# Separate records for the last half tile, state copies on ScalarE, empty places in a queue of small matmuls, and an earlier norm in a diffusion backbone step

**Trace summary.** The page is one execution under the profiler, slowest core; times in us unless marked ns, Lnnn a source line. Parts: engine busy times, 40 slices in busy tenths (PEclk is TensorE's granted clock), DMA queues, the critical chain, the costliest instruction groups (busy, mean ns, idle before and its releaser), DMA issues.

```text
span 1369.0 us, 22039 instructions; the slowest of 8 cores (1358.6 to 1369.0 us)
## 1 busy us (share of the span) xinstructions
PE 1238.8 (90%) x7570; PEld 644.4 (47%) x7570; DVE 744.7 (54%) x1255; ACT 553.7 (40%) x831; POOL 155.7 (11%) x248
## 2 busy tenths in 40 slices
PE   1587789899899999997999989898999999999994
PEld 1232467654344444443455656655434444444443
DVE  3276233346466556663565646464664566655655
ACT  1487589846311221112474545453552111122132
POOL 3154000000000000000004232332000000000000
PEclk9988999999999999998999999999999999999998
DMA  9903513403451355546211222314135233232013
GB/s 180 245 10 58 112 33 74 83 1 78 112 92 32 73 97 108 94 91 105 50 32 30 79 43 66 77 33 89 36 62 106 49 62 55 39 62 48 15 62 123
DMA packets 20700, 99.18 MB, mean 72 GB/s; under 512 B 3184, under 2 KB 6256, under 8 KB 10992
## 3 DMA queue, kind: packets, MB, share of 16 engines
q0 software_dynamic: 11696, 75.01, 30.5%
q1 hardware_dynamic: 8896, 22.77, 4.8%
HBM read 161.24 MB, written 11.53 MB: 126 GB/s over the span
## 4 chain that ended last, share of the span: by engine, by line
PE 77%; DVE 7%; DMA 6%; ACT 5%; issue 4%; POOL 1%; DVEq 0%; ACTq 0%; SPq 0%; POOLq 0%
PE ps L296 76%; ACT arena L307 3%; DMA xT<-xin 2%; DMA wsl<-wqkv 2%; DVE arena L311 1%; ACT hT L307 1%; DVE tmr L311 1%; PE ps L299 1%; DMA nv<-arena 1%; DVE xT L320 1%; DMA wsl<-w 1%; DVE rsr L311 1%; DVE smallt L1225 1%; ACT rsr L307 0%; DVE arena L320 0%
## 5 line engine op out<-in xcount | busy, mean ns | idle before, releaser
L296 PE MATMUL ps<-hT,wsl 128*128 128x512 bf16 x2544 | 587.7, 386 | 25.2 <-ACT hT L307 13.6
L307 ACT ACTIVATE arena<-ps 128x512 f32<-128x512 f32 (+2 forms) x332 | 250.7, 768 | 502.2 <-PE ps L296 487.1
L296 PE MATMUL ps<-arena,wsl 128*128 128x512 bf16 (+1 forms) x1920 | 411.5, 369 | 6.8 <-DMA wsl<-w 5.8
L296 PEld LDWEIGHTS ps<-hT,wsl 128*128 128x128 bf16 x2544 | 249.7, 99 | 328.0 <-issue 54.0
L320 DVE SCALAR_TENSOR_TENSOR xT<-ps,modT,xT 128x512 f32<-128x512 f32 (+1 forms) x392 | 284.7, 738 | 112.8 <-PE ps L296 88.9
L296 PEld LDWEIGHTS ps<-arena,wsl 128*128 128x128 bf16 x1920 | 182.2, 98 | 198.9 <-issue 14.7
L311 DVE TENSOR_TENSOR arena<-arena 128x512 bf16<-128x512 f32 x192 | 132.7, 692 | 218.6 <-ACT arena L307 217.4
L296 PE MATMUL ps<-arena 128*128 128x129 bf16 (+2 forms) x1296 | 143.3, 257 | 19.2 <-DVE hT L326 8.2
L296 PE MATMUL ps<-scT,wsl 128*128 128x2 bf16 x768 | 100.7, 165 | 23.0 <-DMA wsl<-w_mod 18.2
L296 PEld LDWEIGHTS ps<-arena 128*128 128x128 bf16 x1296 | 93.2, 97 | 51.1 <-issue 26.9
L307 ACT ACTIVATE hT<-xT 128x512 bf16<-128x512 f32 (+1 forms) x98 | 56.5, 590 | 102.7 <-DVE xT L320 90.1
(11 more groups left out here) (93 smaller groups left out, 665.4 us busy)
## 6 DMA issues: line engine op xcount, KB each, us to landing
wsl<-w POOLq DMA_DIRECT2D x32, 1024.0 KB, 8.6
wsl<-w_mod POOLq DMA_DIRECT2D x24, 1024.0 KB, 9.3
wsl<-wr POOLq DMA_DIRECT2D x8, 1024.0 KB, 9.3
xT<-xin SPq DMA_DIRECT2D x3, 2048.0 KB, 19.0
yT<-xT SPq DMA_DIRECT2D x8, 512.0 KB, 2.8
wsl<-wqkv POOLq DMA_DIRECT2D x3, 1024.0 KB, 25.3
ns<-rsr SPq DMA_DIRECT2D x11, 256.0 KB, 2.2
wsl<-wo POOLq DMA_DIRECT2D x2, 1024.0 KB, 8.9
```

The lines of the kernel that those rows point to most:

```text
L296: return S.op("pe", lambda: nc.tensor.matmul(out, lhsT, rhs, start=start, stop=stop), r, w, inc)
L307: return S.op("act", lambda: nc.scalar.activation(out=out, in_=in_, func=func, **kw), r, w)
```

**Old kernel.**

| what | before |
| --- | --- |
| median of 3 runs | 1369.76 us |
| the profiled execution's own time | 1370.53 us |
| its span (slowest core; others from 1358.6 us) | 1369.0 us |
| TensorE matmul busy | 1238.8 us (90%) |
| VectorE busy | 744.7 us (54%) |
| ScalarE busy | 553.7 us (40%) |
| share of TensorE's line 296 in the chain of waits | 76% |

**Computes.**

```python
for i in range(DEPTH):                       # DEPTH = 2, D_MODEL = 1024, D_FF = 4096
    mc = adaln_params(c_ctx[None, :], w_mod[i], b_mod[i])   # six (shift, scale, gate) vectors
    ms = adaln_params(c, w_mod[i], b_mod[i])
    hp = modulate(rms_norm(xp, norm_g[i, 0]), mc[0], mc[1])
    hs = modulate(rms_norm(xs, norm_g[i, 0]), ms[0], ms[1])
    # i == 0: attention; i == 1: retention, whose context states are outputs (new_state_ret)
    xp = xp + mc[2] * op
    xs = xs + ms[2] * os_
    hp = modulate(rms_norm(xp, norm_g[i, 1]), mc[3], mc[4])
    hs = modulate(rms_norm(xs, norm_g[i, 1]), ms[3], ms[4])
    xp = xp + mc[5] * sq_relu_mlp(hp, mlp_w1[i], mlp_w2[i])
    xs = xs + ms[5] * sq_relu_mlp(hs, mlp_w1[i], mlp_w2[i])
y_prompt = rms_norm(xp, final_norm_g)
y_sample = rms_norm(xs, final_norm_g)
```

**Modification.** Four parts. (1) The second half of the last tile gets buffer records of its own for the residual (`half_x`) and for the squares (`half_h`), copied from those of the whole tile ahead of the last projection, and a row of `rsr` of its own. (2) All eight copies of the context states of retention out of PSUM are put on ScalarE; four were on VectorE. (3) Each block of modulation matmuls in the queue is followed by 12 empty places. (4) The norm of the last tile, laid between the first groups of an MLP, begins after the first group and no longer after the second, and its modulation of channel blocks 1, 4 and 7 is on VectorE (before: of block 3).

```diff
             if spread:
                 tiny_q.extend(ops)
                 tiny_q.append(fin)
+                tiny_q.extend([lambda: None] * 12)
...
+    half_x = []
+    half_h = []
+
+    def split_last():
+        for k in range(8):
+            for dst, src in ((half_x, b_xT[k][2]), (half_h, b_hT[k][2])):
+                b = Buf(f"half{k}_{len(dst)}")
+                b.w = src.w
+                b.r = list(src.r)
+                dst.append(b)
+
     def tile_norm(l, wn, t, sqv=None, c0=0, w=512):
...
-        ru = t + 1
+        ru = 0 if c0 else t + 1
         sqs = {}
+        xbuf = lambda kc: half_x[kc] if c0 else b_xT[kc][t]
 
         def sq(kc):
             def f():
-                sqs[kc] = (hT[:, kc, sl], b_hT[kc][t]) if sqv is None else sqv()
-                act(sqs[kc][0], xT[:, t, kc, cs], AF.Square, [b_xT[kc][t]], [sqs[kc][1]])
+                sqs[kc] = (hT[:, kc, sl], half_h[kc] if c0 else b_hT[kc][t]) if sqv is None else sqv()
+                act(sqs[kc][0], xT[:, t, kc, cs], AF.Square, [xbuf(kc)], [sqs[kc][1]])
             return f
...
-                    if kc != 3:
+                    if kc not in ((1, 4, 7) if t == 2 else (3,)):
                         act(hT[:, kc, sl], tmr[:, u, :], AF.Identity, [b_tm[u], b_gs[l][wn], b_mod[l][wsh]], [b_hT[kc][t]], bias=sh, scale=g_)
...
-                    x_ = xT[:, t, kc, cs]; xb = b_xT[kc][t]
+                    x_ = xT[:, t, kc, cs]; xb = xbuf(kc)
                     stt(x_, x_, fngt[:, kc:kc + 1], rsr[:, ru, cs], ALU.mult, ALU.mult, [xb, b_rs[ru], b_const], [xb])
                 k0 = kcs[0]
-                S.dma("sp", o_yT[:, t, k0:k0 + 2, cs], xT[:, t, k0:k0 + 2, cs], reads=[b_xT[k][t] for k in kcs], chan=b_xd[t])
+                S.dma("sp", o_yT[:, t, k0:k0 + 2, cs], xT[:, t, k0:k0 + 2, cs], reads=[xbuf(k) for k in kcs], chan=b_xd[t])
...
-            stt(x_, ps[:, bk, 0:w], modT[:, l, wg * 8 + o, n:n + 1], x_, ALU.mult, ALU.add,
-                [b_ps[bk], b_mod[l][wg], b_xT[o][t]], [b_xT[o][t]])
+            xb = half_x[o] if c0 else b_xT[o][t]
+            stt(x_, ps[:, bk, 0:w], modT[:, l, wg * 8 + o, n:n + 1], x_, ALU.mult, ALU.add, [b_ps[bk], b_mod[l][wg], xb], [xb])
...
-                for p_ in mix([lambda oc=oc, t=t: grp(oc, t) for t in range(3) for oc in range(4)], head_tail, 1):
+                for p_ in mix([lambda oc=oc, t=t: grp(oc, t) for t in range(3) for oc in range(4)], head_tail, 0):
...
         steps.append(drain)
+        if parts:
+            steps.append(split_last)
         out, tail = w2_last()
...
-                cp("dve" if d else "act", sg, ps[:, bk, :], [b_ps[bk]], [sgb])
+                cp("act", sg, ps[:, bk, :], [b_ps[bk]], [sgb])
```

**Outcome.** New time over old: 0.9854, so faster.

| | before | after |
| --- | --- | --- |
| median | 1369.74 us (4 runs) | 1350.15 us (4 runs) |
| span of the profiled execution, slowest core | 1369.0 us (core 7) | 1348.2 us (core 3) |
| TensorE matmul busy | 1238.8 us (90%) | 1230.2 us (91%) |
| VectorE / ScalarE busy | 744.7 / 553.7 us | 742.7 / 553.1 us |

The ratio of the times is 0.9854, 95% interval 0.984 to 0.9868, so 1.5% faster; the medians differ by 19.6 us. Some executions run several per cent slower, with one half of the cores at a lower clock; the ratios, and the medians given for the experiments, leave them out (of the four before, the one of 1494.97 us). TensorE's work is the same (7570 matmuls in both); what shrank is waiting, and time at the lower clock.

What follows compares the result with a forecast made beforehand. TensorE was taken to bound the kernel (76% of the chain of waits). Four terms of 5.5, 4, 4.5 and 1.5 us sum to 15.5 us; with some returning as other waits, 1356 us was predicted, range 1348 to 1365.

Steps and rivals of the forecast that it cites:

- All four places: Where TensorE or the last transfers wait: the end 5.5 us, two hand-offs 4 us, state staging 4.5 us, modulation 1.5 us.
- the end of the kernel: Last tile's second half: own records remove residual adds' waits of 2.33 and 2.35 us for output transfers; 5.5 us saved.
- The hand-offs from norm to MLP: Last tile's norm to MLP, twice: starting one group (1.7 us) earlier removes most of TensorE's wait; 4 us in all.
- Dividing the modulation looks neutral: At the hand-offs: modulation split 5 to 3 between ScalarE and VectorE, some pairs gaining, others losing; no separate size.
- State staging: Retention heads: TensorE waits 8.7 us for VectorE's copies; ScalarE is idle sooner at three of four heads; 4.5 us gained.
- The empty places: Modulation in the MLPs: TensorE waits 4.8 us for VectorE; 1.5 us gained.
- the one wait of 2.4 us: Longest modulation wait for VectorE, taken to lie in a forced drain, where empty places do nothing.
- The strongest case against: ScalarE handles both second-pair blocks, hand-offs each lengthen 2 us, staging delays ScalarE's other work; gain cancelled, 1372 us.

**Why the prediction was right in its direction and range, and too small in its size.**

The forecast was 1356 us with a range of 1348 to 1365; 1350.15 us was measured, a gain of 19.6 us where 13.8 had been forecast. All four places that it named are places where time was gained, but the size of every one was off, and the errors partly cancelled: by the medians of the stretches, three terms forecast at 11.0 us gave 19.4, and the fourth, forecast at 4.5, gave 1.2 in its own stretch. That the time fell inside the range, 2 us from its lower end, owes something to this.

**The main cause is the end of the kernel.** The stretch from the last weight transfer to the end went from 107.27 to 98.41 us, 8.9 of the gain. With the half tile's records shared again, and all else as changed, it took 107.87 us and the kernel 1359.34 us beside 1370.35 us before: without the records the change gains 11.0 us and not 19.6. The forecast said 5.5 us, from two waits of 2.33 and 2.35 us of residual adds for output transfers of the first half. This mechanism was right: with own records for the residual, but not for the squares, the stretch was 101.16 us, 6.1 us below the kernel before. The step that failed is that these waits were taken for all that the sharing cost. The first two residuals of the second half are squared before the first half's matmul by ones is issued. Through the shared record of the squares that matmul waited for squares that it does not read, 3.13 us of idle TensorE in the trace before, and the two halves' squares lie in different columns. That record alone was worth 2.75 us (101.16 against 98.41 us): the wait went from 3.13 to 1.45 us, and behind the longer one the granted clock on the core profiled before was 0.50.

**The hand-offs from norm to MLP were the second cause, 7.2 us by medians (3.1 and 4.1; 6.1 us by means of the cores) for a forecast of 4.** That the earlier start makes most of the gain was right: with the norm begun after the second group again the two hand-offs took 28.03 and 27.37 us in place of 24.69 and 24.31, and the kernel 1357.2 us. The start itself, one group earlier, is worth 1.65 us at each: so much lies between the two kernels on cores where the clock did the same (26.34 and 24.69 us at layer 0 with the clock at 1.00 throughout, 27.65 and 26.00 us at layer 1 where it fell in both). The rest is time at the lower clock: with the late start the granted clock fell to 0.50 at 14 of 16 hand-offs (eight cores, two each), with the early one at 6. On the slowest core with the late start 27 matmuls took 8.86 us, at 0.50 for at least 4 us; at 1.00 they took 6.12. The term was mis-sized because one group and the clock together were put in as 2 us for each hand-off, though the windows before show the slowest core at 0.50 for more than 5 us behind each wait. At layer 1 the late start leaves about 1.1 us of the gain unexplained (28.44 before, 27.37 with it); which other part of the change gave them was not singled out.

**"Dividing the modulation looks neutral" was wrong on the bad side.** With the old division and the early start the hand-offs took 24.5 and 23.8 us on all eight cores; with the new one 24.7 or 26.4, and 24.3 or 26.0. The length of the chain of ScalarE and VectorE operations was judged well (0.2 and 0.5 us at full clock). What was missed is that the new division makes one unbroken TensorE wait, 1.95 us on the core shown for layer 0, of the two of 1.39 and 0.33 us with a matmul between them, and that the granted clock behind it fell to 0.50 at 6 of 16 hand-offs (eight cores, two each), each time for 1.7 us more; with the old division it fell at none. Whether the shorter waits or the matmul between them kept the clock up is not shown. Timed, the two kernels cannot be told apart (ratios 0.9844 and 0.9854 with intervals that overlap).

**State staging gave 1.3 us in the retention stretch, and some 2 us in all, of the 4.5 forecast.** The step that failed is that a wait removed was taken as time gained. With four copies on VectorE again, 8.7 us of waits came back and the retention stretch grew from 303.09 to 304.43 us; the hand-off to the MLP of layer 1, at the lower clock on all eight cores, took 25.72 us, 0.8 us over the mean of the change. On ScalarE the last copy of a head stands ahead of the normalization that the next transposes need; in the first head the wait before one transposition fell from 1.53 to 0.40 us, and a new one of 0.45 us arose behind it. At the fourth head the old wait of 3.8 us turned into one for the scaled output weights (total 0.9 us before, 3.5 us after), as the forecast had expected in part. The Trainium skill says, in "PSUM — Partial Sum Buffer", section "Engine vs sequencer instructions", that the queues of ScalarE, VectorE and GpSimd are strictly first in, first out; the trace agrees (in the changed kernel the normalization had its factors at 752.18 us and started at 753.10, behind the copy that started at 752.61).

**The empty places gave 3.3 us for a forecast of 1.5.** Without them the kernel took 1354.4 us, and 2.4 and 0.9 us came back in the two MLPs (277.47 to 279.88 and 229.52 to 230.44 us). It was right that the one wait of 2.4 us would stay: it is the only one left after. The mistake was a discount on the others. Their idle time in the trace before is 4.8 - 2.4 = 2.4 us in six crossings, and removing them gave more than that.

The strongest case against, ScalarE's added work cancelling the gain, occurred in kind (staging, division) but not in size.

What stays open: whether the half tile's own row of `rsr` counts was not tried by itself, since it went with the records. The start and the wait for the first retention weights vary by several microseconds between cores in both kernels and were not studied. Why the same hand-off loses the clock on some cores and not on others is open.

**What to carry to other kernels.**

Where a scheduler keeps one record for a buffer, list every record that two pieces of work share and do not need to, not only the one whose wait the trace names: two records here cost 6.1 and 2.75 us, and the second was seen only as a wait "for ScalarE" of 3.13 us. Price a wait of TensorE with the lower clock behind it, from the windows after it, and price a wait that is moved to another in-order engine with what then stands behind it. When cores and executions differ by more than the parts of a change, cut the trace at the same instruction on every core: the stretches of the two MLPs behind the hand-offs agreed to 0.02 us where whole times scattered by microseconds. Where a stretch has two lengths, count the cores with each, since a median hides it.

**What the runs showed of the hardware that was not expected.**

The same work with the same program took one of two lengths at the hand-offs, 24.68 or 26.38 us in layer 0 and 24.31 or 26.00 us in layer 1 in the changed kernel, nothing between, from core to core (one core of the kernel without empty places took 25.76 us); the longer one has the granted clock of 0.50 behind a wait of about 2 us, the shorter one 1.00. With two shorter waits and one matmul between them (1.39 and 0.33 us), all eight cores kept the upper clock at both hand-offs; with 1.03 and 2.41 us, in the kernel with the late start, six of eight lost it at layer 0. The length of the wait does not settle it: behind an unbroken wait of 1.95 us all eight cores lost the clock in one kernel (layer 1, copies on VectorE), behind one of 2.22 us three of eight in the change.

The idle time that the profile gives TensorE can be less than what the wait costs: six crossings with 2.4 us of idle time between them were worth 3.3 us. Two of them showed 0.76 us of idle and four 0.21 us; these four cost (2.41 - 0.92) / 4 = 0.37 us each, if the first crossing of that MLP cost 0.92 us, as the single one of the other MLP did.
